# Routing of a mixture-of-experts step: choices and mask sums made per token tile during the out-projection, ranks from one sum of products, tile one-hots on POOL

## The chip, the cores and the metric

The kernel runs on one core of one Trainium2 chip. Its engines are TensorE (PE in the profile, PEld for its weight loads), VectorE (DVE), ScalarE (ACT), GpSimd (POOL) and SyncE (SP), which issues most DMAs. The metric is the device time of one execution in microseconds. Three runs of the kernel before took 1559.14, 1565.89 and 1566.51 us, median 1565.89 us.

## The reference

One decoder layer on 1024 prompt tokens and 32 sample tokens: a gMLP mixer and a sparse attention side by side, an output projection, a layer norm, and a mixture of 32 SwiGLU experts in 4 groups of 8. The part that matters here is the routing:

```python
gp = softmax(x @ w_group_router); g_sel = argmax(gp); g_w = gp[g_sel]
el = einsum('nd,dge->nge', x, w_expert_router)[:, g_sel]
top_p, top_e = top_k(softmax(el), 2)
wts = g_w * top_p / sum(top_p)
eid = g_sel * 8 + top_e                  # two experts for each token
order = argsort(eid)                     # tokens sorted by expert
hid = silu(ragged_dot(x[tok], w_gate, sizes)) * ragged_dot(x[tok], w_up, sizes)
y = segment_sum(ragged_dot(hid, w_down, sizes) * wts[order])
```

## The kernel before

The work is a row of blocks. Between two blocks all engines meet. Inside a block each engine has its own list of instructions, written out by hand, and semaphores between the engines. Three blocks matter.

**The out-projection block** (from L1350) walks over nine token tiles in the order `DT`: prompt tiles 0 to 6, then the tile of 32 sample tokens, then prompt tile 7. Steps are counted n = 0 to 8 below. In step n PE multiplies the tile by the output weights (L1453), then turns the router logits of step n-2 back to token rows (L1408), then transposes and multiplies the normed tile of step n-1 (L1390, L1400). DVE takes the product (L1604), adds the residual (L1607), makes statistics (L1608 to L1610), normalises (L1618) and makes `h2`, the experts' input (L1627, L1628). POOL makes 1/sqrt of the variance (L1542, L1544) and, once `h2` is there, `x1` of the tile with two operations over 1024 elements (L1549, L1551); in the last step DVE does these two itself (L1631, L1632). ACT empties PSUM, the logits too (L1484). In steps 0 to 3 DVE also does parts of the sample attention's top-k and softmax. It waits for nothing else before it takes the next product.

**The routing block** (from L1699). SP issues the six weight loads of experts 0 and 1, 2 MB each (L1704). DVE makes the choices for all nine tiles at once, in operations over [128, 9 tiles, ...]: maximum, one-hot (the function `one_hot`, four operations), the chosen group's logits, two times maximum and one-hot, the masks `mk` and their sum `msum` (L1729 to L1748). PE multiplies `msum` by the constant `before` (who stands earlier in the tile) and by `ones` (counts of each tile), L1812 and L1813. Meanwhile DVE makes the weights of the two choices (L1751 to L1756). Then it adds the tiles' counts one after the other (L1761, nine times), makes the ranks (L1762), how many extra slots of 96 rows each expert needs (L1764 to L1768), and for each of the two choices rank, base and expert (L1772, L1773), slot tile and position (L1774 to L1782). At last it makes 18 pairs of one-hots, `onepos` over 128 positions and `onetile` over 55 slot tiles (L1788, L1789). PE multiplies each pair into one sum (L1816), which is the list of tokens by slot. DVE copies it to `tokens` (L1799).

**The expert block.** POOL gathers 96 token rows of `h2` for each slot by `tokens` (L1943, indirect DMA); PE transposes them (L1886), runs gate and up (L1894) and down (L1903). SP loads the weights of expert e+2 when PE has finished with those of expert e (L1922). DVE first makes 18 diagonal matrices of the weights (L2068) for the last block, then its part of the experts. The routing makes 40 steps of this loop in these data.

## Time and profile before

| | us |
|---|---|
| median of three runs | 1565.89 |
| the profiled execution | 1561.62 |
| its span | 1559.4 |
| PE busy | 1414.2 |
| DVE busy | 570.0 |
| ACT busy | 372.2 |
| POOL busy | 326.5 |
| mean GB/s over the span | 241 |

The span is what the trace shows; the profiled execution's own time is 2.2 us longer. Busy times are sums over all stages, so PE's 91% does not tell what a single stage waits for. In the page's 40 slices of 39 us, PE falls to 7 and 2 tenths in slices 19 and 20, where the out-projection ends and the routing block stands. There the granted clock of PE falls too.

### The profile page before, as it was taken

To read this page: it belongs to the slowest core of one execution; us is meant where nothing else is said; L and a number is where in the kernel's file an instruction comes from. 1 tells how busy PE (TensorE), PEld (TensorE's weight loads), DVE (VectorE), ACT (ScalarE), POOL (GpSimd) and SP (SyncE) were. 2 spreads that over 40 slices of the span, in tenths; PEclk is the share of its full clock that TensorE was granted. 3 is DMA by queue.
4 is the path that set the end of the run, shared out by engine and by line. 5 is a ranking of instruction groups with operands and counts; after the bars stand their busy time and mean duration, and the time that the engine had idled before them with its cause. 6 is when DMAs were issued, how large, how long until landed. Compare 5 with 4: busy or idle time off the path is not lost. (4 is left out here: it accounts for less than half of the span.)

```text
span 1559.4 us, 25014 instructions
## 1 busy us (share of the span) xinstructions
PE 1414.2 (91%) x9464; PEld 671.2 (43%) x9464; DVE 570.0 (37%) x1266; ACT 372.2 (24%) x827; POOL 326.5 (21%) x495
## 2 busy tenths in 40 slices
PE   5989999999999899997289999999999999999955
PEld 2644444444466644453234444444444444444421
DVE  1246999970355448435810111011111011100129
ACT  1334555311466431111011111111111111111114
POOL 0217544596200014322000000000000000000037
PEclk8999999999899999998589999999999999999978
DMA  8808211221121163301869999999999999999845
GB/s 316 308 17 274 67 62 61 88 88 61 29 79 40 46 188 109 108 29 53 333 239 388 378 405 406 405 403 407 407 403 400 407 407 405 397 402 397 317 150 197
DMA packets 96366, 377.30 MB, mean 242 GB/s; under 512 B 19567, under 2 KB 37039, under 8 KB 82988
## 3 DMA queue, kind: packets, MB, share of 16 engines
q1 hardware_dynamic: 72924, 319.15, 53.0%
q10 hardware_dynamic: 16384, 32.52, 6.1%
q0 software_dynamic: 6992, 24.78, 5.1%
q8 instruction: 39, 0.64, 0.2%
q14 instruction: 27, 0.22, 0.0%
HBM read 340.59 MB, written 35.81 MB: 241 GB/s over the span
## 5 line engine op out<-in xcount | busy, mean ns | idle before, releaser
L1894 PE MATMUL psum<-wgu,xgT 128*32 128x256 f32 (+1 forms) x3840 | 428.7, 453 | 5.5 <-DMA wgu<-in_w_up_dram 4.6
L1894 PEld LDWEIGHTS psum<-wgu,xgT 128*32 128x32 f32 (+1 forms) x3840 | 170.6, 119 | 261.4 <-issue 212.3
L678 PE MATMUL psum<-w_sb,mixT 128*128 128x512 f32 x512 | 232.2, 607 | 10.4 <-ACT u L873 8.0
L1903 PE MATMUL psum<-wd,hidT 128*32 128x256 f32 (+1 forms) x1920 | 220.7, 454 | 0.0
L678 PEld LDWEIGHTS psum<-w_sb,mixT 128*128 128x128 f32 x512 | 96.6, 194 | 135.1 <-issue 113.5
L1943 POOL DMA_INDIRECT xg<-h_dram,tokens x33 | 30.4, 922 | 548.1 <-PE psum L1886 499.6
L1903 PEld LDWEIGHTS psum<-wd,hidT 128*32 128x32 f32 (+1 forms) x1920 | 79.7, 118 | 127.5 <-issue 101.0
L2057 DVE TENSOR_TENSOR hid<-silu,psum 128x256 f32<-128x256 f32 x40 | 16.9, 422 | 282.7 <-ACT silu L2003 282.7
L1453 PE MATMUL psum<-w_o,mixT 128*128 128x512 f32 x256 | 111.6, 594 | 1.1 <-PEq L1165 1.1
L980 DVE TENSOR_SCALAR_CACHE_REDUCE above<-bias,cand 128x384 int8<-128x384 f32 (+3 forms) x128 | 108.3, 846 | 4.6
L2003 ACT ACTIVATE silu<-psum 128x256 f32<-128x256 f32 x40 | 15.4, 384 | 325.5 <-PE psum L1894 325.5
L1453 PEld LDWEIGHTS psum<-w_o,mixT 128*128 128x128 f32 x256 | 48.1, 190 | 60.8 <-issue 60.8
L2078 DVE COPY yy<-psum 128x256 f32<-128x256 f32 x32 | 13.6, 424 | 157.5 <-PE psum L1903 157.5
L2059 DVE TENSOR_TENSOR hid<-silu,psum 128x128 f32<-128x128 f32 x40 | 11.5, 288 | 123.4 <-ACT silu L2005 123.4
L2166 PE MATMUL psum<-y,diag 128*128 128x512 f32 (+1 forms) x72 | 33.9, 626 | 22.3 <-DMA y<-ys_dram,slot 22.3
L1886 PE MATMUL psum<-const,xg 96*128 96x96 f32 x328 | 42.6, 273 | 11.6 <-DMA xg<-h_dram,tokens 11.6
L795 ACT ACTIVATE prob<-prob,nmin 128x128 f32<-128x128 f32 (+7 forms) x64 | 48.7, 766 | 0.0
L896 ACT ACTIVATE near<-bias,cand 128x768 int8<-128x768 f32 x32 | 29.9, 935 | 70.3 <-DVE cand L987 68.6
L1886 PEld LDWEIGHTS psum<-const,xg 96*128 96x128 f32 x328 | 40.0, 205 | 11.7 <-DMA xg<-h_dram,tokens 11.7
L2028 ACT ACTIVATE yy<-psum 128x512 f32<-128x512 f32 x32 | 19.1, 597 | 105.1 <-PE psum L1903 105.1
L633 PE MATMUL psum<-w_idx,mixT 128*128 128x324 f32 (+1 forms) x144 | 43.2, 455 | 0.0
L600 PE MATMUL psum<-const,prob 128*128 128x128 f32 x288 | 41.7, 284 | 0.9 <-ACT qT L916 0.2
(375 smaller groups left out, 1597.9 us busy)
## 6 DMA issues: line engine op xcount, KB each, us to landing
wgu<-in_w_gate_dram SPq DMA_DIRECT2D x40, 2048.0 KB, 17.7
wgu<-in_w_up_dram SPq DMA_DIRECT2D x40, 2048.0 KB, 22.7
wd<-in_w_down_dram SPq DMA_DIRECT2D x40, 2048.0 KB, 23.3
ada_b<-in_w_ada_dram ACTq DMA_DIRECT2D x16, 1024.0 KB, 4.9
ys_dram<-yy ACTq DMA_DIRECT2D x80, 128.0 KB, 8.4
ys_dram<-zero SPq DMA_DIRECT2D x22, 384.0 KB, 4.7
ada_a<-in_w_ada_dram SPq DMA_DIRECT2D x4, 2048.0 KB, 15.7
w_sb<-in_w_in_dram SPq DMA_DIRECT2D x4, 2048.0 KB, 10.1
```

What stands on the lines that cost most here:

```text
L600: last = nc.tensor.transpose(bank[BTB[n % 3]][:, col:col + P], src, c("ident"))
L633: last = nc.tensor.matmul(bank[2 + n % 2][0:r, 0:IDX_W], mixT[:, k, t * P:t * P + r], w_idx[:, k, :], start=(k == 0), stop=(k == DC - 1))
L678: last = nc.tensor.matmul(bank[2 + n % 2], mixT[:, k, t * P:(t + 1) * P], w_sb[:, k, n0:n0 + 512], start=(k == 0), stop=(k == DC - 1))
L795: s.activation(x, x, ACT.Exp, bias=nmin[:, e:e + 1], scale=-1.0, accum_out=den[:, e:e + 1]).then_inc(b_exp, 1)
L896: s.activation(near[:, n - ON_DVE, 0:(b + 1) * P], score_of(b), ACT.Sign, bias=cand[:, n:n + 1], scale=-1.0, accum_out=under[:, n:n + 1]). ...
L980: then(v.tensor_scalar(above[:, 0:(t + 1) * P], score_of(t), cand[:, n:n + 1], 0.0, ALU.is_lt, ALU.add, accum_out=under[:, n:n + 1]))
L1453: last = nc.tensor.matmul(out[half], mixT[:, k, t * P:(t + 1) * P], w_o[:, k, half * 512:(half + 1) * 512], start=(k == 0), stop=(k == DC ...
L1886: last = nc.tensor.transpose(bank[1 if k < 4 else 7][:, (k % 4) * CAP:(k % 4 + 1) * CAP], x[:, k, :], c("ident", CAP)[:, 0:CAP])
L1894: last = nc.tensor.matmul(out[m * j:m * j + m, 0:2 * w], xgT[:, b, k, first:first + m], wgu[:, b, :, k, w * j:w * j + w], start=(k == 0), ...
L1903: last = nc.tensor.matmul(out[m * j:m * j + m, 0:w], hT(k), wd[:, b, k, w * j:w * j + w], start=(k == 0), stop=(k == KD - 1))
L1943: nc.gpsimd.indirect_dma_start(out=xg[:, e % 2, :], out_offset=None, in_=h2_dram[:, :], in_offset=bass.IndirectOffsetOnAxis(ap=tokens[0:CA ...
L2166: last = nc.tensor.matmul(bank[2 * (t % 4) + half][0:r, :], diag[0:r, k, t, 0:r], y[0:r, t % 4, half * 512:(half + 1) * 512], start=(k == ...
```

## The change

Five parts.

1. A new DVE function `route(m)` makes the choices of one tile in 21 operations (23 for the sample tile): `gs`, group one-hot, chosen group's logits, two one-hots, `ex`, masks, `msum`, and a running sum `cum` of the masks. It is called at the end of step n >= 2 for m = n - 2, and twice more after the last step (for steps 7 and 8). `one_hot` now takes three operations, with scalars read per partition.
2. The routing block no longer makes choices. PE starts with three products at once: `before` times `msum` and `ones` times `cum` into one sum, which is the rank, and `ones` times the last `cum`, the totals.
3. DVE handles both choices in one operation each, over [128, 2, 9, ...]; the nine adds, the rank add and one or two small steps are gone.
4. The 18 `onetile` go from DVE to POOL, with a semaphore of their own; DVE makes the 18 `onepos` in a row, and the slot numbers after them.
5. The six operations for the weights go to the head of DVE's part of the expert block, ahead of the 18 diagonal matrices.

```diff
+                    def one_hot(dst, x, top, n, scratch):
+                        then(v.scalar_tensor_tensor(out=scratch, in0=x, scalar=top, in1=c("first")[:, 0:n], op0=ALU.is_equal, op1=ALU.mult))
+                        then(v.tensor_reduce(pm[:, :], scratch, AX, ALU.max))
+                        then(v.tensor_scalar(dst, scratch, pm[:, 0:1], None, ALU.is_equal))
+
+                    def route(m):
+                        t = DT[m]
+                        G, E = logit[:, t, 0:NG], logit[:, t, NG:NG + NE].rearrange("p (g e) -> p g e", g=NG)
+                        dve.wait_ge(d_lte, m + 1)
+                        then(v.tensor_reduce(gmax[:, :], G, AX, ALU.max))
+                        then(v.tensor_scalar(gs[:, t, :], G, gmax[:, 0:1], None, ALU.subtract))
+                        one_hot(ohg[:, 0:NG], G, gmax[:, 0:1], NG, gpri[:, 0:NG])
...
+                        then(v.tensor_tensor(picked, E, of_group, ALU.mult))
+                        then(v.tensor_reduce(el[:, :], picked.rearrange("p g e -> p e g"), AX, ALU.add))
+                        then(v.tensor_reduce(m1[:, :], el[:, :], AX, ALU.max))
+                        one_hot(oh[0][:, :], el[:, :], m1[:, 0:1], EPG, pri[:, :])
+                        then(v.scalar_tensor_tensor(out=el[:, :], in0=oh[0][:, :], scalar=NEG_INADM, in1=el[:, :], op0=ALU.mult, op1=ALU.add))
...
+                        then(v.tensor_tensor(msum[:, t, :], mk[:, 0, t, :], mk[:, 1, t, :], ALU.add))
+                        after = DT[m + 1] if m + 1 < TA else TA
+                        then(v.tensor_tensor(cum[:, after, :], cum[:, t, :], msum[:, t, :], ALU.add))
...
+                        if n >= 2:
+                            route(n - 2)
+                    for m in (TA - 2, TA - 1):
+                        route(m)
...
-                    for t in range(TA):
-                        then(v.tensor_tensor(base[:, t + 1, :], base[:, t, :], bank[3][:, t * NE:(t + 1) * NE], ALU.add))
...
+                    def picked(dst, x):
+                        then(v.tensor_tensor(prod2[:, :, :, :], mk[:, :, :, :], x, ALU.mult))
+                        then(v.tensor_reduce(dst, prod2[:, :, :, :], AX, ALU.add))
...
+                @block.gpsimd
+                def _(pool):
+                    pool.wait_ge(e_tile, 1)
+                    for k in range(2):
+                        for t in range(TA):
+                            nc.gpsimd.tensor_scalar(onetile[:, k * TA + t, :], c("iota")[:, 0:SLOTS + 1], tile_of[:, k, t:t + 1], c("token")[:, t:t + 1],
+                                                    ALU.is_equal, ALU.mult).then_inc(e_onet, 1)
...
-                    nc.tensor.matmul(bank[3][:, 0:TA * NE], c("ones"), m, start=True, stop=True).then_inc(e_pre, 1)
+                    nc.tensor.matmul(bank[2][:, 0:TA * NE], c("before"), flat(msum[:, :, :]), start=True, stop=False)
+                    nc.tensor.matmul(bank[2][:, 0:TA * NE], c("ones"), flat(cum[:, 0:TA, :]), start=False, stop=True).then_inc(e_pre, 1)
+                    nc.tensor.matmul(bank[3][:, 0:NE], c("ones"), cum[:, TA, :], start=True, stop=True).then_inc(e_pre, 1)
                     for n in range(2 * TA):
-                        pe.wait_ge(e_one, 2 * n + 2)
+                        pe.wait_ge(e_one, n + 1)
+                        pe.wait_ge(e_onet, n + 1)
```

On DVE, at the end of step 7 (the 32 sample rows) and the start of step 8, there stands before (`h_5139` is `h2`):

```order
L1618 TENSOR_SCALAR z<-z,mv 32x1024
L1625 TENSOR_TENSOR h_5139<-z,ln_g 32x1024
L1626 TENSOR_TENSOR h_5139<-h_5139,ln_b 32x1024
L1627 TENSOR_TENSOR h_5139<-h_5139,scale_s 32x1024
L1628 TENSOR_TENSOR h_5139<-h_5139,shift_s 32x1024
L1604 TENSOR_TENSOR z<-psum,gate_5143 128x1024
```

The product of step 8 is the next thing after `h2` of step 7. In the changed kernel the same place begins so (`route(5)`, its first eleven operations):

```order
L1676 TENSOR_TENSOR h_5139<-h_5139,shift_s 32x1024
L1616 TENSOR_REDUCE gmax<-logit 128x1
L1617 TENSOR_SCALAR gs<-logit,gmax 128x4
L1608 SCALAR_TENSOR_TENSOR gpri<-logit,gmax,const 128x4
L1609 TENSOR_REDUCE pm<-gpri 128x1
L1610 TENSOR_SCALAR ohg<-gpri,pm 128x4
L1621 TENSOR_TENSOR prod<-logit,ohg 128x32
L1622 TENSOR_REDUCE el<-prod 128x8
L1623 TENSOR_REDUCE m_5170<-el 128x1
L1608 SCALAR_TENSOR_TENSOR pri<-el,m_5170,const 128x8
L1609 TENSOR_REDUCE pm<-pri 128x1
L1610 TENSOR_SCALAR oh_5164<-pri,pm 128x8
```

All 21 operations of a tile now stand between `h2` of one step and the product of the next.

On DVE in the routing block before, from PE's counts to the first slot steps (`k` = 0):

```order
L1761 TENSOR_TENSOR base<-base,psum 128x32 x9
L1762 TENSOR_TENSOR rank<-psum,base 128x288
L1764 TENSOR_TENSOR over<-base,const 128x320
L1765 TENSOR_REDUCE extra<-over 128x32
L1766 SCALAR_TENSOR_TENSOR incl<-const,extra 128x32
L1767 TENSOR_TENSOR ebase<-incl,extra 128x32
L1768 TENSOR_SCALAR ebase<-ebase 128x32
L1772 TENSOR_TENSOR prod<-mk,rank 128x288
L1773 TENSOR_REDUCE rr<-prod 128x9
L1772 TENSOR_TENSOR prod<-mk,ebase 128x288
L1773 TENSOR_REDUCE eb<-prod 128x9
```

At the same place in the changed kernel:

```order
L1764 TENSOR_TENSOR over<-psum,const 128x320
L1765 TENSOR_REDUCE extra<-over 128x32
L1766 SCALAR_TENSOR_TENSOR incl<-const,extra 128x32
L1767 SCALAR_TENSOR_TENSOR ebase<-incl,extra 128x32
L1757 TENSOR_TENSOR prod<-mk,psum 128x576
L1758 TENSOR_REDUCE rr<-prod 128x18
L1757 TENSOR_TENSOR prod<-mk,ebase 128x576
L1758 TENSOR_REDUCE eb<-prod 128x18
L1772 TENSOR_TENSOR ge<-rr,const 128x180
L1773 TENSOR_REDUCE jj<-ge 128x18
L1774 SCALAR_TENSOR_TENSOR pos_of<-jj,rr 128x18
```

Before, PE's counts were followed by nine adds, a rank add and two rounds of nine-wide operations; now one round over both choices stands there. On POOL the 18 tile one-hots stand after its last operation of the out-projection block:

```order
L1560 TENSOR_TENSOR mv<-mv,const 128x1
L1366 UNCONDITIONAL_BRANCH
L1796 UNCONDITIONAL_BRANCH
L1801 TENSOR_SCALAR onetile<-const,tile_of 128x55 x18
L1736 UNCONDITIONAL_BRANCH
```

Before, POOL had no instruction in the routing block.

## Rows read from the trace of the kernel before

**Rows 1.** Windows: us, busy PE, PEld, DVE, ACT, POOL, PEclk, DMA share, GB/s.
```profile
764.00:768.00 4.00, 3.41 (x16) 3.41 (x17) 3.97 (x20) 0.00 (x0) 0.00 (x0) 0.50 1.00 411
...
1202.00:1254.00 52.00, 51.58 (x463) 22.33 (x461) 5.66 (x15) 6.41 (x15) 2.74 (x3) 1.00 1.02 405
```

**Rows 2.** Timeline of PE: start us, us, operation [idle before, releaser].
```profile
747.15 1.33 PE L1812 MATMUL psum<-msum,const 128*128 128x288 f32 x2 [8.71 <-DVE msum L1748]
...
764.59 7.93 PE L1816 MATMUL psum<-onetile,onepos 128*128 128x55 f32 x36 [15.16 <-DVE onetile L1789]
784.08 1.54 PE L1886 MATMUL psum<-const,xg 96*128 96x96 f32 x8 [11.56 <-DMA xg<-h_dram,tokens]
```

**Rows 3.** Timeline of DVE, steps 6 to 8 and the routing block.
```profile
701.03 1.23 DVE L1628 TENSOR_TENSOR h<-h,shift 128x1024 f32<-128x1024 f32 x1
708.84 1.21 DVE L1604 TENSOR_TENSOR z<-psum,gate_s 32x1024 f32<-32x1024 f32 x1 [6.58 <-PE psum L1474]
...
718.40 1.21 DVE L1628 TENSOR_TENSOR h<-h,shift_s 32x1024 f32<-32x1024 f32 x1
722.77 1.23 DVE L1604 TENSOR_TENSOR z<-psum,gate 128x1024 f32<-128x1024 f32 x1 [3.16 <-PE psum L1453]
...
732.60 1.22 DVE L1632 TENSOR_TENSOR mixT<-mixT,ln_b 128x1024 f32<-128x1024 f32 x1
738.98 0.19 DVE L1729 TENSOR_REDUCE gmax<-logit 128x9 f32<-128x36 f32 x1 [5.16 <-PEq L1350]
...
749.58 0.09 DVE L1759 MEMSET base<- 128x32 f32 x1 [1.27 <-PE psum L1813]
...
773.87 0.22 DVE L1799 CAST tokens<-psum 128x55 int32<-128x55 f32 x1
```

**Rows 4.** Groups of DVE by shape: busy us, mean ns of one.
```profile
L1761 DVE TENSOR_TENSOR base<-base,psum 128x32 f32<-128x32 f32 x9 | 1.7, 187 | 0.3
L1772 DVE TENSOR_TENSOR prod<-mk,rank 128x288 f32<-128x288 f32 x2 | 0.9, 458 | 0.1
L1773 DVE TENSOR_REDUCE rr<-prod 128x9 f32<-128x288 f32 x2 | 0.9, 454 | 0.1
L1777 DVE TENSOR_TENSOR eb<-eb,jj 128x9 f32<-128x9 f32 x2 | 0.3, 170 | 0.1
L1294 DVE TENSOR_SCALAR relw<-psum,wrow 128x4 f32<-128x4 f32 x1 | 0.2, 210 | 0.0
```

**Rows 5.** Timeline of POOL after step 7's `h2`.
```profile
719.69 2.34 POOL L1549 TENSOR_TENSOR z<-z,ln_g 32x1024 f32<-32x1024 f32 x1 [5.91 <-DVE h L1628]
722.10 2.34 POOL L1551 TENSOR_TENSOR z<-z,ln_b 32x1024 f32<-32x1024 f32 x1
```

**Rows 6.** Timeline of DVE in the search for the top-k, operations over 6 elements.
```profile
294.80 1.19 DVE L983 TENSOR_TENSOR miss<-under,const 128x6 f32<-128x6 f32 x1
296.02 0.17 DVE L984 SCALAR_TENSOR_TENSOR miss<-miss,cand 128x6 f32<-128x6 f32 x1
296.22 1.12 DVE L985 TENSOR_TENSOR low<-low,miss 128x6 f32<-128x6 f32 x1
```

**Rows 7.** Timeline of POOL in the same microseconds.
```profile
294.70 1.26 POOL L564 TENSOR_TENSOR vg<-vg,aln_g 128x512 f32<-128x512 f32 x1
296.05 1.27 POOL L565 TENSOR_TENSOR vg<-vg,aln_b 128x512 f32<-128x512 f32 x1
```

**Rows 8.** Groups of POOL by shape, the two ends for a short one-input operation.
```profile
L2152 POOL TENSOR_SCALAR rstd<-rstd 128x1 f32<-128x1 f32 x8 | 6.0, 749 | 6.7 <-ACT dev L2183 6.4
L533 POOL COPY idx_nat<-idx_nat 128x64 f32<-128x64 f32 x8 | 1.9, 237 | 0.5
```

**Rows 9.** DMA issues at 776.2 us: count, us to landing.
```profile
xg<-h_dram,tokens POOLq DMA_INDIRECT x1, 7.8
```

**Rows 10.** DMA issues from 838 to 890 us: count, us to landing.
```profile
xg<-h_dram,tokens POOLq DMA_INDIRECT x3, 12.1
```

**Rows 11.** DMA issues at 741.9 us: the last of the six weight loads.
```profile
wd<-in_w_down_dram SPq DMA_DIRECT2D x1, 2048.0 KB, 30.2
```

More of the change, by code:

```diff
@@ L1735, in _ @@
-                    then(v.tensor_reduce(el[:, :, :], prod[:, :, :, :].rearrange("p t g e -> p t e g"), AX, ALU.add))
-                    for k in range(2):
-                        then(v.tensor_reduce(m12[:, k, :], el[:, :, :], AX, ALU.max))
-                        one_hot(oh[k][:, :, :], el[:, :, :], m12[:, k, :], EPG, first, pri[:, :, :])
-                        if k == 0:
-                            then(v.scalar_tensor_tensor(out=el[:, :, :], in0=oh[0][:, :, :], scalar=NEG_INADM, in1=el[:, :, :],
-                                                        op0=ALU.mult, op1=ALU.add))
@@ L1764, in _ @@
-                    then(v.tensor_tensor(over[:, :, :], bc(base[:, TA, :].unsqueeze(2), P, NE, NSTEP), bc(c("steps").unsqueeze(1), P, NE, NSTEP), ALU.is_gt))
+                    def picked(dst, x):
+                        then(v.tensor_tensor(prod2[:, :, :, :], mk[:, :, :, :], x, ALU.mult))
+                        then(v.tensor_reduce(dst, prod2[:, :, :, :], AX, ALU.add))
+                    experts = c("iota")[:, 0:NE].unsqueeze(1).unsqueeze(1)
+                    picked(ei[:, :, :], bc(experts, P, 2, TA, NE))
@@ L1765, in _ @@
+                    dve.wait_ge(e_pre, 2)
+                    total = bank[3][:, 0:NE]
+                    then(v.tensor_tensor(over[:, :, :], bc(total.unsqueeze(2), P, NE, NSTEP), bc(c("steps").unsqueeze(1), P, NE, NSTEP), ALU.is_gt))
                     then(v.tensor_reduce(extra[:, :], over[:, :, :], AX, ALU.add))
                     then(v.tensor_tensor_scan(incl[:, :], c("ones")[:, 0:NE], extra[:, :], 0.0, ALU.mult, ALU.add))
[L1767 removed]
@@ L1784, in _ @@
-                    then(v.tensor_copy(slot[:, :, :], slot_f[:, :, :]))
+                    then(v.scalar_tensor_tensor(out=ebase[:, :], in0=incl[:, :], scalar=float(NE - 1), in1=extra[:, :], op0=ALU.add, op1=ALU.subtract))
+                    rank = bank[2][:, 0:TA * NE].rearrange("p (t e) -> p t e", e=NE)
+                    picked(rr[:, :, :], bc(rank.unsqueeze(1), P, 2, TA, NE))
+                    picked(eb[:, :, :], bc(ebase[:, :].unsqueeze(1).unsqueeze(1), P, 2, TA, NE))
+                    limits = c("steps").unsqueeze(1).unsqueeze(1)
@@ new lines, in _ @@
+                    then(v.tensor_tensor(ge[:, :, :, :], bc(rr[:, :, :].unsqueeze(3), P, 2, TA, NSTEP), bc(limits, P, 2, TA, NSTEP), ALU.is_ge))
+                    then(v.tensor_reduce(jj[:, :, :], ge[:, :, :, :], AX, ALU.add))
+                    then(v.scalar_tensor_tensor(out=pos_of[:, :, :], in0=jj[:, :, :], scalar=-float(CAP), in1=rr[:, :, :], op0=ALU.mult, op1=ALU.add))
+                    then(v.tensor_tensor(eb[:, :, :], eb[:, :, :], jj[:, :, :], ALU.add))
+                    then(v.tensor_tensor(ei[:, :, :], ei[:, :, :], eb[:, :, :], ALU.subtract))
@@ L1786, in _ @@
+                    then(v.scalar_tensor_tensor(out=ei[:, :, :], in0=jj[:, :, :], scalar=0.0, in1=ei[:, :, :], op0=ALU.is_equal, op1=ALU.mult))
+                    v.tensor_tensor(tile_of[:, :, :], ei[:, :, :], eb[:, :, :], ALU.add).then_inc(e_tile, 1)
                     for k in range(2):
@@ L2065, in _, with then @@
                     n_extra = count_extras(dve)
+                    done = [0]
+                    def then(ins):
+                        done[0] += 1
+                        ins.then_inc(f_wt, 1)
+                        dve.wait_ge(f_wt, done[0])
+                    then(v.tensor_reduce(gsum[:, :], gs[:, :, :], AX, ALU.add))
+                    then(v.reciprocal(gw[:, :], gsum[:, :]))
+                    then(v.tensor_scalar(pw[:, :], ex[:, :], 1.0, None, ALU.add))
+                    then(v.reciprocal(pw[:, :], pw[:, :]))
+                    then(v.tensor_tensor(weight[:, 0, :], gw[:, :], pw[:, :], ALU.mult))
+                    then(v.tensor_tensor(weight[:, 1, :], weight[:, 0, :], ex[:, :], ALU.mult))
                     for k in range(2):
```

111 lines of the change are left out of this document (37 added, 74 removed).

## The prediction

> **What bounds the kernel now.** I read the windows by stretch first, then PE's timeline around the routing block, then DVE's and POOL's in the same stretch. In the expert block PE is busy 51.58 of 52 us while the 16 DMA engines are as full as they get, at 405 GB/s [rows 1]. The change touches nothing of that loop, so its 40 steps only begin earlier or later, and their end moves with them. What can move is the start of the first expert: PE's transposes at 784.08, released by the gather [rows 2]. Ahead of it stands one chain: DVE's step 8, the logits of that step, DVE's routing block from 738.98 to 774.09 (773.87 + 0.22), with PE inside it twice, then the gather [rows 2, 3]. All that I price is how this chain gets shorter or longer. Two reserves lie beside it: DVE waits 5.16 us for the last logits before the routing block, and waits for PE's product 6.58 us before step 7 and 3.16 us before step 8 [rows 3].
>
> **Cost of one operation.** A DVE operation over 9 elements takes 0.170 us, over 32 elements 0.187, over 288 elements 0.458 (a reduction 0.454) [rows 4]. So it costs about 0.16 us and 1.05 ns for each element. With a scalar read per partition even 4 elements take 0.210 [rows 4]. Where an operation waits for the one before, 0.035 us come on top: 294.80 + 1.19 ends at 295.99 and the next starts at 296.02 [rows 6]. Cutting a batch of nine tiles into nine single ones therefore saves next to nothing for each operation.
>
> **The price of `route`.** 21 operations: 5 over 32 elements at 0.187 + 0.035 = 1.11 us; the strided reduction over 32, which no row shows, I take at 0.26 (bounds 0.22 and 0.49, as one over 32 and one over 288); 7 with a scalar per partition at 0.245 = 1.72; 8 others at 0.205 = 1.64. Sum 4.7 us; 5.2 for the sample tile, which has two more. The bounds for a whole tile: 4.2 if the scalar costs nothing, 5.3 if the strided and the broadcast forms cost more.
>
> **Where it waits for POOL.** As soon as `h2` is there, POOL starts its two operations over 1024 elements, 719.69 to 722.03 and 722.10 to 724.44 after step 7 [rows 5]. `route` starts in the same moment. In the search, a DVE operation over 6 elements, normally 0.17 us, took 1.19 and 1.12 and ended when POOL's operation ended (295.96 and 297.32); the one that fell in POOL's gap took 0.17 [rows 6, 7]. So a DVE operation with two inputs in SBUF stands still while POOL's runs. `route`'s second operation is caught by the first of POOL's two, the third slips through the gap, the fourth is a reduction with one input, and the fifth is caught by the second. When POOL is done, 4.8 us after `h2`, sixteen operations are left: 4.7 less 1.1 for the first five, 3.6 us. `route` in a step thus ends 8.4 us after `h2`, not 4.7. The Trainium skill (GPSIMD Engine Reference, Key points) says that GpSimd shares its SBUF interfaces with VectorE and contends with instructions in a 2-port mode or with two SBUF inputs; by that rule, rows 6 and 7 are what must happen, and it speaks against placing `route` there.
>
> **Steps 6 to 8.** Up to step 5 the slack holds the 8.4 us or loses a little of it ahead of PE's next product, which PE never waits for. In step 6 `h2` ends at 702.26; +8.4 = 710.7 against the product at 708.84: 1.9 us late [rows 3]. Step 7's `h2` then ends at 719.61 + 1.9 = 721.5, still before PE asks for it (722.8, after its last product). Its `route` ends at 729.9, against the product of step 8 taken at 722.77 before: +7.1 us on the chain, for here nothing is left to hide it [rows 3]. Step 8 ends at 733.82 + 7.1 = 740.9. Now POOL is idle, and three routes follow (steps 6, 7, 8): 4.7 + 5.2 + 4.7 = 14.6, to 755.5. The last logits come at 738.7 + 7.1 = 745.8 and are early. The meeting of the engines costs 0.3 us: the block starts at 755.8, where it was 738.98.
>
> **The routing block.** PE starts at once. Before, two products of 288 columns began at 747.15 and DVE went on at 749.58, 2.43 us [rows 2, 3]; a third small one adds 0.4. So DVE goes on at 755.8 + 0.1 + 2.8 = 758.7; its expert numbers (1.6 us) are hidden by that wait. Then fifteen operations to `tile_of`: two over 320 elements at 0.49, two over 32 at 0.22 and 0.19, four over 576 at 0.76, two over 180 at 0.34, five over 18 at 0.17 and 15 gaps: 6.5 us, to 765.2. The lists: POOL's first one-hot 0.3, then PE. Its 18 products took 7.93 us at a granted clock of 0.50, that is the 1.2 GHz level, and once it had started at 764.59 PE was busy all of the 3.41 us to 768 [rows 1, 2]. PE at that level is thus itself nearly the limit (7.93 / 18 = 0.44), and making the pairs faster buys almost nothing. Lists at 765.5 + 7.9 = 773.4, `tokens` 0.35 later, and 0.5 us for POOL and DVE in each other's way with the one-hots: 774.3. Before: 774.09. What the block saves, 35.1 - 18.5 = 16.6 us, is what the routes add: 7.1 + 14.6 less the 4.9 that they fill of the wait for logits.
>
> **POOL's one-hots** are not in the trace. A copy of 64 elements takes 0.237, one over 1 element in company of DVE 0.749 [rows 8]. At 0.24 to 0.44 each PE is the limit and the price is 0; at 0.749 they take 13.5 us and cost 5.3. I take 0.3, near the first row, as the size is the same, and keep both ends.
>
> **The first gather.** Before, it ran when the weight loads had ended (741.9 + 30.2 = 772.1) and landed in 7.8 us [rows 9, 11]. Now the six loads start 16.8 us later and end at about 789, and the gather from 776.4 on runs among them. Among other loads it took 12.1 from 838 to 890 [rows 10]; the bounds are -0.3 and +4.3, I take +1. The loads themselves are early enough: they land in the order of issue, and only the last, which expert 1 wants at the end of its step, is still on its way when expert 0 starts at 786.
>
> **The weights** (six operations, 1.3 us) and the diagonals run while the gather is on its way, in the ten us between `tokens` (774.09) and PE's first transposes (784.08): nothing. If that cover went, 1.3. The two exponentials on ACT cost nothing for the same reason.
>
> **Sum.** +0.2 for the chain, +1 for the gather, rounded up for what I may have left out: +1.5 us. The profiled execution took 1561.62 (span 1559.4 and 2.2 around it), so 1563.1 by its own scale; on the median of 1565.89 it would be 1567.4. The shown runs lie on both sides, and I put the forecast between the two, at 1565.
>
> A second rule of the Trainium skill (VectorE: DVE Perf Modes, The TRN2 errata) gives a table of 58 cycles and the element count for an operation, and warns of many small tiles. By the 58 cycles an operation over 8 elements would take 0.07 us as an estimate, a route 2.2, and the chain would be some 10 us shorter. The trace shows 0.170, so this gain is not there; the page itself says that the row under-predicts.
>
> **Rivals.**
> - The two engines don't hold each other up in `route` (a scalar operation over 4 elements may need no second port, and the gap may favour DVE). Then step 6's route ends at 707.0, in time, and step 7's at 719.61 + 4.7 = 724.3: +1.5 and not +7.1. The change is 5.6 better, -4.1: about 1561. Against it stand rows 6 and 7. Chance 0.15. With the lowest price of an operation (4.2 a route, 4.5 routes on the chain) another 2 us go.
> - Slower: POOL's one-hots become the limit. Past 0.44 us each, PE waits for POOL; at 0.749, +5.3: +6.8, about 1570 to 1572. For it: DVE's 18 position one-hots run at the same time, and hold POOL up as in rows 6 and 7 (from the other side). Against: DVE is through with its 18 in 4 us. Chance 0.15.
> - Slower too: the gather at 12.1 us as in rows 10. +4.8, about 1569. Chance 0.15.
> - The change doesn't shorten the block (PE's sums or the wide operations cost more than their length says): +3 or more, 1568. Chance 0.05.
> The forecast itself: 0.5, and 1560 to 1570 by itself.
>
> **Range and chances.** 1554 (the first rival, a run as low as 1559.14) to 1574 (the second, on the highest run). A measurement of this kernel tells about 0.5%, 7.8 us, from no change; the shown runs lie 0.47% apart. Every case is nearer than that, so "same" holds most: 0.68. Faster by more: 0.14, from the first rival and the spread. Slower by more: 0.18, from the two slow ones together.
>
> **What would show it.** In the profile after: the time from step 7's `h2` to step 8's product (8.4 us; 4.7 says the first rival); the length of the three routes in a row (14.6); the routing block from its start to `tokens` (18.5, before 35.1); POOL's spacing of the 18 one-hots (under 0.44) and PE's 18 products (7.9 at the low clock); the first gather's landing (8.8); PE's first transposes at 785 to 786. The forecast is wrong if the block starts well before 750, or if the experts' loop itself takes another time.

## The result, and the profile after

The change makes the kernel a little slower. The changed kernel took 1567.68 us (median of 20 runs, 1563.23 to 1572.36), the kernel before 1561.22 (20 runs on the same chip, 1557.01 to 1568.33). The ratio is 1.0041, 95% interval 1.0026 to 1.0055: +6.4 us, between 4.1 and 8.6. The forecast was +1.5 us on the profile's scale, and 1565 us by itself. I had named 7.8 us as the least that a measurement tells; 20 runs of each resolve less.

The profiled execution took 1571.06 us, its span is 1569.2. Single executions differ by some us in stretches that no edit here touches: the anchor below lies between 668.6 and 676.4 us in the sixteen traces. So all times of places below count from one anchor, the first attention-value product of the out-projection block (674.4 us in the trace before, 672.7 after), so that what lies ahead of it falls out.

| us from the anchor | before | after | shift |
|---|---|---|---|
| DVE takes step 8's product | 48.4 | 56.6 | +8.2 |
| routing block starts | 64.5 | 82.7 | +18.1 |
| `tile_of` is there | 89.0 | 91.8 | +2.8 |
| `tokens` is there | 99.7 | 104.7 | +5.0 |
| PE's first transposes | 109.7 | 115.2 | +5.6 |
| expert 1 starts | 130.9 | 137.2 | +6.3 |

(Shifts are taken before rounding.) The last row agrees with the measured +6.4. The program behind it is as it was; in these two executions the rest took 754.1 and 759.4 us, and the sixteen traces spread from 751.8 to 766.1 there, so the spans of two traces can't be compared. First two windows of the changed kernel (columns as in [rows 1]): PE's list of tokens, and the loop.

```profile
765.52:777.12 11.60, 10.44 (x36) 8.99 (x36) 4.98 (x21) 0.00 (x0) 10.70 (x17) 0.50 1.02 427
1202.00:1254.00 52.00, 51.69 (x461) 22.20 (x455) 5.67 (x15) 6.40 (x15) 2.72 (x3) 1.00 1.02 406
```

In the loop PE is busy 51.69 of 52 us, as in [rows 1]. In the list of tokens 18 products that took 7.93 us before fill 11.60, with gaps (10.44 busy), and POOL is busy 10.70 of them.

PE's timeline of the changed kernel, against [rows 2]:

```profile
755.37 1.30 PE L1812 MATMUL psum<-msum,const 128*128 128x288 f32 x2 [10.87 <-PEq L1366]
756.46 1.16 PE L1813 MATMUL psum<-cum,const 128*128 128x288 f32 x2
757.42 0.47 PE L1814 MATMUL psum<-cum,const 128*128 128x32 f32 x2
765.52 3.65 PE L1818 MATMUL psum<-onetile,onepos 128*128 128x55 f32 x10 [7.63 <-DVE onepos L1781]
769.80 7.21 PE L1818 MATMUL psum<-onetile,onepos 128*128 128x55 f32 x26 [0.63 <-POOL onetile L1801]
787.92 1.54 PE L1889 MATMUL psum<-const,xg 96*128 96x96 f32 x8 [10.91 <-DMA xg<-h_dram,tokens]
790.16 12.98 PE L1897 MATMUL psum<-wgu,xgT 128*64 128x512 f32 x96 [0.70 <-ACT xgT L2002]
```

Its 18 products span 11.49 us (765.52 to 777.01) where they took 7.93, with a wait released by POOL's `onetile` between them. POOL's timeline, against [rows 5]:

```profile
720.43 2.34 POOL L1565 TENSOR_TENSOR z<-z,ln_g 32x1024 f32<-32x1024 f32 x1 [5.91 <-DVE h L1676]
722.85 2.33 POOL L1567 TENSOR_TENSOR z<-z,ln_b 32x1024 f32<-32x1024 f32 x1
...
764.58 11.64 POOL L1801 TENSOR_SCALAR onetile<-const,tile_of 128x55 f32<-128x55 f32 x18 [30.27 <-DVE tile_of L1778]
779.42 1.19 POOL L1946 DMA_INDIRECT xg<-h_dram,tokens  x1 [3.20 <-issue]
```

POOL makes the 18 one-hots in 11.64 us, 0.65 apart on average. The average hides two paces. The first five, the sixth, and the other twelve, with DVE's operation beside the sixth:

```profile
764.58 3.80 POOL L1801 TENSOR_SCALAR onetile<-const,tile_of 128x55 f32<-128x55 f32 x5 [30.27 <-DVE tile_of L1778]
```

```profile
768.35 1.31 POOL L1801 TENSOR_SCALAR onetile<-const,tile_of 128x55 f32<-128x55 f32 x1
```

```profile
768.33 0.88 DVE L1787 TENSOR_TENSOR below<-incl,const 1x704 f32<-1x704 f32 x1
```

```profile
769.64 6.58 POOL L1801 TENSOR_SCALAR onetile<-const,tile_of 128x55 f32<-128x55 f32 x12
```

Beside DVE's 18 `onepos` POOL needs 0.76 for each, beside DVE's operation with two inputs 1.31, and when DVE is out of the way 0.54 to 0.55. At 0.54 all 18 would take about 9.8 us, an estimate from the last twelve; so DVE's company makes about 1.9 of the 11.64. DVE's timeline from step 7's `h2` on, against [rows 3]:

```profile
719.14 1.21 DVE L1676 TENSOR_TENSOR h<-h,shift_s 32x1024 f32<-32x1024 f32 x1
720.28 0.14 DVE L1616 TENSOR_REDUCE gmax<-logit 128x1 f32<-128x4 f32 x1
720.45 2.35 DVE L1617 TENSOR_SCALAR gs<-logit,gmax 128x4 f32<-128x4 f32 x1
722.84 2.37 DVE L1608 SCALAR_TENSOR_TENSOR gpri<-logit,gmax,const 128x4 f32<-128x4 f32 x1
725.24 0.16 DVE L1609 TENSOR_REDUCE pm<-gpri 128x1 f32<-128x4 f32 x1
...
729.30 1.22 DVE L1652 TENSOR_TENSOR z<-psum,gate 128x1024 f32<-128x1024 f32 x1
...
738.85 1.23 DVE L1680 TENSOR_TENSOR mixT<-mixT,ln_b 128x1024 f32<-128x1024 f32 x1
739.99 0.15 DVE L1616 TENSOR_REDUCE gmax<-logit 128x1 f32<-128x4 f32 x1
...
754.62 0.19 DVE L1636 TENSOR_TENSOR cum<-cum,msum 128x32 f32<-128x32 f32 x1
...
764.29 0.18 DVE L1778 TENSOR_TENSOR tile_of<-ei,eb 128x18 f32<-128x18 f32 x1
764.38 3.61 DVE L1781 TENSOR_SCALAR onepos<-const,pos_of 128x128 f32<-128x128 f32 x18
...
777.12 0.21 DVE L1794 CAST tokens<-psum 128x55 int32<-128x55 f32 x1 [6.41 <-PE psum L1818]
```

The two operations over 4 elements at 720.45 and 722.84 end with POOL's two over 1024. Step 8's product is taken at 729.30, 8.95 us after `h2` (in step 6 it was 8.99). The three routes in a row last from 739.99 to 754.81, 14.8 us. `tokens` now waits for PE, which waits for POOL.

### The profile page after: what moved, and what is told of

Read it like the earlier page. It is cut to its first block and busy times, and to the rows that moved or that the text cites. A ratio compares the mean times of both kernels' runs of the same rounds, so it can differ in the third digit from the quotient of the medians.

```text
span 1569.2 us, 25179 instructions
## 1 busy us (share of the span) xinstructions
PE 1418.4 (90%) x9466; PEld 673.0 (43%) x9466; DVE 615.3 (39%) x1387; ACT 372.1 (24%) x827; POOL 336.0 (21%) x513
## 3 DMA queue, kind: packets, MB, share of 16 engines
q1 hardware_dynamic: 72924, 319.15, 52.7%
## 5 line engine op out<-in xcount | busy, mean ns | idle before, releaser
L2060 DVE TENSOR_TENSOR hid<-silu,psum 128x256 f32<-128x256 f32 x40 | 16.8, 421 | 285.9 <-ACT silu L2006 285.9
L2062 DVE TENSOR_TENSOR hid<-silu,psum 128x128 f32<-128x128 f32 x40 | 11.5, 287 | 123.5 <-ACT silu L2008 123.5
## 6 DMA issues: line engine op xcount, KB each, us to landing
wgu<-in_w_gate_dram SPq DMA_DIRECT2D x40, 2048.0 KB, 18.2
```

## The experiments

Each but e8, e9 and e14 was timed in alternation with the kernel before, and the ratio is to it, with its 95% interval. Of e8, e9 and e14 there is one execution, read by its trace alone. Beside the time by the ratio stands the shift of expert 1's start in the trace (us, against before; `tokens` and transposes counted from the anchor).

| | `tokens` | transposes | expert 1 | time by the ratio |
|---|---|---|---|---|
| before | 99.7 | 109.7 | | |
| changed | 104.7 | 115.2 | +6.3 | +6.4 |
| e1 | 102.3 | 113.1 | +3.6 | +3.3 |
| e2 | 102.8 | 113.8 | +4.0 | +3.9 |
| e3 | 96.3 | 106.7 | -1.7 | -3.9 |
| e4 | 100.5 | 112.0 | +3.1 | 0.0 |
| e5 | 100.6 | 114.3 | +6.0 | +5.8 |
| e6 | 89.8 | 103.6 | -6.3 | -5.0 |
| e7 | 92.3 | 103.8 | -4.7 | -6.2 |
| e10 | 89.8 | 96.2 | -12.7 | -4.7 |
| e11 | 89.8 | 96.3 | -12.8 | -12.6 |
| e12 | 99.7 | 106.1 | -3.0 | -4.2 |
| e13 | 104.6 | 115.9 | +6.5 | +5.9 |

### Where the routes stand, and who makes the one-hots

**e1** takes part 4 alone back: DVE makes the pairs.

```diff
                             v.tensor_scalar(onepos[:, k * TA + t, :], ...
+                            v.tensor_scalar(onetile[:, k * TA + t, :], c("iota")[:, 0:SLOTS + 1], tile_of[:, k, t:t + 1], ...
-                @block.gpsimd
-                        nc.gpsimd.tensor_scalar(onetile[:, k * TA + t, :], ...
```

> The changed kernel with its 18 tile one-hots back on DVE, in pairs with the position one-hots; all else as changed. Theory (POOL's one-hots are the limit of the lists): POOL took 11.64 us for 18, PE followed it, and tokens came 12.9 us after tile_of. With pairs on DVE every 0.41 us the lists are ready after about 8.3 us, and tokens after some 10.4, when DVE is through with its own small steps behind the pairs. So 2.4 us off the changed kernel. Rival (the first expert is held by its weights or by the gather among the weight loads, or by PE's low clock): tokens come earlier but the first expert's transposes stay at the same distance from the weight loads, and the time changes by less than 0.5 us.

Measured 1566.06 us, ratio 1.0021 [1.0002, 1.0041]; `tokens` 2.3 us earlier than in the changed kernel, as expected. PE's 18 products are back at 7.93 us in a piece, and end 4.0 us earlier; then DVE's own small operations behind the pairs end last. So the one-hots on POOL cost 4.0 us at PE and, against pairs on DVE, 2.3 at `tokens`.

**e2** calls `route` of steps 2 to 7 between the statistics and the normalising, where DVE waits for POOL anyway and POOL's two long operations haven't begun.

```diff
-                        if n >= 2:
+                        if n == TA - 1:
                             route(n - 2)
...
+                        if 2 <= n < TA - 1:
+                            route(n - 2)
                         dve.wait_ge(d_rs, n + 1)
                         then(v.tensor_scalar(zz, zz, mv[0:r, b, 0:1], ...
```

> The changed kernel with the route of a tile moved, in steps 2 to 7, from behind h2 to ahead of the normalisation, where POOL has only two operations over one element; in step 8 it stays where it was. Theory (POOL's two long operations hold route up, and in steps 6 and 7 that is on the chain): each route takes 4.7 us and not 8.9; h2 of step 7 comes some 3.8 us later than before the change, and step 8's product is taken at most 1 us late and not 8.3. POOL's operations for step 7 now run beside step 8's start on DVE and give back 1 to 3 us. So 5 us off the changed kernel (3.5 to 7). Rival (the 21 operations themselves are the cost, wherever they stand): 0 to 1 us off.

Missed: `tokens` only 1.8 us earlier than in the changed kernel, ratio 1.0025 [1.0004, 1.0045]. Step 8's product was taken 3.4 us earlier, but still 4.8 later than before (expected: at most 1 later). PE's timeline in e2 says why:

```profile
699.70 2.36 PE L1461 MATMUL psum<-w_o,mixT 128*32 128x512 f32 x20
701.98 0.25 PE L1424 MATMUL psum<-const,lgT 36*128 36x36 f32 x1
704.93 1.09 PE L1406 MATMUL psum<-const,h 128*128 128x128 f32 x8 [2.70 <-DVE h L1678]
706.76 3.43 PE L1416 MATMUL psum<-h2T,rw 128*36 128x128 f32 x16 [0.74 <-ACT h2T L1517]
```

The product of the 32 sample rows is short (3.64 us, against 14.00 for 128 rows), so PE asks for step 6's `h2` early and now waits 2.70 us for it. Its next 16 products take 3.43 us instead of 1.94: behind the wait the granted clock of 706 to 710 us was 0.62 on average, where it had been 1.00. Together that is 4.2 of the 4.4 us by which step 7's product comes later than before, and step 8's product ends at 52.7 instead of 48.3. The slack that I had counted on DVE was needed by PE. Of the 3.4 us won at step 8's product another 1.6 went in step 8, where POOL's two long operations of step 7 now run: DVE's addition of the residual took 2.33 us instead of 1.23, and the wait for POOL's 1/sqrt 1.51 instead of 1.00.

**e4** is both edits together.

> Both: the tile one-hots on DVE and route ahead of the normalisation. Theory: the two gains add up, 2.4 + 5 = 7.4 us off the changed kernel, 1 us less than before the change. Rival (both only move the start of an expert block that something else holds): no more than the larger of the two alone.

`tokens` 4.2 us earlier than in the changed kernel (1.8 + 2.3 from the two alone), 1563.02 us, ratio 1.0000 [0.9979, 1.0021]. The gains add; the sum is less than the 7.4 expected, because e2's part is.

**e9** shortens POOL's two operations over 1024 elements behind step 7's `h2` to one element each; `x1` of the sample rows is left out by it.

```diff
+                        if n == NSAMP:
+                            g.tensor_scalar(mv[0:r, b, 0:1], mv[0:r, b, 0:1], 1.0, None, ALU.mult).then_inc(d_pool, 1)
...
                         g.tensor_tensor(x1t, wide(z[0:r, b, :]), ...
```

> The changed kernel without POOL's two operations over 1024 elements in step 7 (x1 of the 32 sample rows is left out); two operations over one element stand in their place. Theory (POOL's long operations hold DVE's route up in full): the route of step 7 ends 4.7 to 4.9 us after its h2 and not 8.95, and step 8's product is taken 4.1 us earlier. The route of step 6, where POOL still has its two, keeps its 9 us. Rival (the wait is for something else, say the scalar reads): no change.

DVE's timeline in e9, at the place shown above:

```profile
718.27 0.14 DVE L1621 TENSOR_REDUCE gmax<-logit 128x1 f32<-128x4 f32 x1
718.45 0.23 DVE L1622 TENSOR_SCALAR gs<-logit,gmax 128x4 f32<-128x4 f32 x1
718.71 0.22 DVE L1613 SCALAR_TENSOR_TENSOR gpri<-logit,gmax,const 128x4 f32<-128x4 f32 x1
...
723.03 1.22 DVE L1657 TENSOR_TENSOR z<-psum,gate 128x1024 f32<-128x1024 f32 x1
```

The same two operations take 0.23 and 0.22 us instead of 2.35 and 2.37. Step 8's product is taken 4.3 us earlier (4.1 expected). This shows that POOL held DVE up, and that the route itself costs 4.7 (from `h2` to the product).

**e3** takes part 1 back and keeps the rest: the choices stand in the routing block again, in one batch.

```diff
-                        if n >= 2:
-                            route(n - 2)
-                    for m in (TA - 2, TA - 1):
-                        route(m)
...
+                    one_hot(ohgb[:, :, :], G, gmaxb[:, :], NG, first[:, 0:NG], gprib[:, :, :])
+                    then(v.tensor_tensor(prodb[:, :, :, :], E, bc(ohgb[:, :, :].unsqueeze(3), P, TA, NG, EPG), ALU.mult))
```

> The changed kernel with part 1 undone: the choices for all nine tiles at once at the head of the routing block as before the change, and the nine running sums after them; ranks from one sum of products, the wide operations and POOL's one-hots stay. Theory: the out-projection ends as before the change, 18 us earlier in the chain; the block takes 7.6 us of choices, 2.0 of running sums, then as changed: tokens about 31.9 us after the block's start, against 35.1 before the change and 22.0 changed. So 8 us off the changed kernel and some 3 less than before. Rival (the wide tail or the sums of products cost more than they save): tokens not earlier than before the change, 5 us off the changed kernel or less.

`tokens` 8.4 us earlier than in the changed kernel and 3.4 earlier than before; 1559.41 us, ratio 0.9975 [0.9955, 0.9995]. So parts 2 to 5 gain by themselves, and part 1 costs more than they bring: it shortens the routing block from 31.8 to 22.0 us, and lets it start 18.2 us later.

### What a one-hot costs on POOL

**e8** gives POOL one scalar per partition for the first nine one-hots and none for the other nine; the token numbers, and the multiplication by them, are left out by it.

```diff
-                            nc.gpsimd.tensor_scalar(onetile[:, k * TA + t, :], c("iota")[:, 0:SLOTS + 1], tile_of[:, k, t:t + 1], c("token")[:, t:t + 1],
-                                                    ALU.is_equal, ALU.mult).then_inc(e_onet, 1)
+                            if k == 0:
+                                nc.gpsimd.tensor_scalar(onetile[:, t, :], c("iota")[:, 0:SLOTS + 1], tile_of[:, 0, t:t + 1], None,
+                                                        ALU.is_equal).then_inc(e_onet, 1)
+                            else:
+                                nc.gpsimd.tensor_scalar(onetile[:, TA + t, :], c("iota")[:, 0:SLOTS + 1], float(t), None,
+                                                        ALU.is_equal).then_inc(e_onet, 1)
```

> The changed kernel with POOL's tile one-hots in two cheaper forms, to see what one costs: the nine of the first choice compare with a scalar per partition and multiply by nothing, the nine of the second compare with a constant. The lists are then not the tokens (the token numbers are left out), so the stretch after them tells nothing. Theory (a per-partition scalar costs POOL a read of its own): 0.57 us with two, about 0.4 with one, about 0.25 with none, near the 0.237 of a copy of 64 elements. Rival (the 55 elements or the comparison set it): 0.5 to 0.57 in all forms.

The groups of POOL by shape in e8 (busy us, mean ns of one):

```profile
L1802 POOL TENSOR_SCALAR onetile<-const,tile_of 128x55 f32<-128x55 f32 x9 | 5.3, 657 | 30.3 <-DVE tile_of L1778 30.3
L1805 POOL TENSOR_SCALAR onetile<-const 128x55 f32<-128x55 f32 x9 | 3.1, 349 | 0.5
```

Without a scalar one takes 0.349 us (0.25 was expected). These nine come when DVE's `onepos` are over; most of the nine with one scalar ran beside them, so the means 657 and 349 can't be compared. The shortest with one scalar took 0.417. With two scalars, in the changed kernel, the shortest took 0.563 and the median 0.574, for the same 55 elements. So the form costs some 0.2 us. The form with two scalars is also the one that multiplies, and no run tells the second scalar from the second operation.

**e5** shares the work: DVE makes the tile one-hots of the first choice, POOL those of the second.

```diff
+                            if k == 0:
+                                v.tensor_scalar(onetile[:, t, :], c("iota")[:, 0:SLOTS + 1], tile_of[:, 0, t:t + 1], ...
...
-                    for k in range(2):
+                    for k in range(1, 2):
```

> The changed kernel with the tile one-hots of the first choice (9) on DVE in pairs with its position one-hots, and those of the second (9) on POOL at the same time. Theory: PE at the low clock is then the limit of the lists (8.3 us behind tile_of, as in the first experiment), POOL's nine are ready after some 5.5 us, and DVE is through with its small steps after 8.7 us: tokens 9 us after tile_of, where the changed kernel took 12.9 and all 18 on DVE 10.5. So 3.8 us off the changed kernel. Rival (POOL and DVE hold each other up by turns, so that 27 operations on DVE beside 9 on POOL take as long as 36 on DVE): tokens 10.5 us or more after tile_of.

`tokens` came 8.8 us behind `tile_of` (12.9 in the changed kernel), as expected, but the transposes only 0.9 us earlier, and the time is 1567.0 us, ratio 1.0037 [1.0014, 1.0060]. What was won at the lists went into the gather.

**e6** builds on e5. `route` runs in steps 2 to 5 alone, where there is slack; the tiles of steps 4 to 6 are done in one batch behind step 8, those of steps 7 and 8 in another.

```diff
-                        if n >= 2:
+                        if 2 <= n <= 5:
                             route(n - 2)
-                    for m in (TA - 2, TA - 1):
-                        route(m)
+                    routes(4, 3, TA - 2)
+                    routes(7, 2, TA)
```

> As the experiment before it (tile one-hots split over DVE and POOL), and no route in steps 6 and 7: the choices of the tiles of steps 4, 5 and 6 are made three wide behind step 8's last operation, while its logits are on their way, and those of steps 7 and 8 two wide behind it. Steps 2 to 5 keep their routes. Theory: step 8's product is taken as early as before the change (0 and not 8.3 us late); two batches of some 5.9 us each, 11.8 and not 14.7 us; the routing block starts 7 us later than before the change (changed: 18), and tokens come some 10 us earlier than before the change, 15 earlier than changed. The time follows: 15 us off the changed kernel, 8 to 10 less than before. Rival (the experts' end is set by DMA and not by their start): the gain at tokens is there, and half of it or less reaches the end.

`tokens` 9.9 us earlier than before, transposes 6.0, time 1556.64 us, ratio 0.9968 [0.9948, 0.9987]: 5.0 us by the ratio, where 8 to 10 were expected. `tokens` came as expected, but the gather took 11.7 us instead of 7.8.

**e7** is e3 with the shared one-hots of e5.

> The choices of all nine tiles in one batch in the routing block, as in e3, and the tile one-hots shared: those of the first choice by DVE, those of the second by POOL, as in e5. Theory: the two gains add, since they lie one behind the other. Block start as before (64.5 us behind the first attention-value product), tile_of at 83.4 as in e3, tokens 8.9 us later (92.3, where e3 had 96.3 and after 104.7). The six weight loads start at 64.5 and take about 29.5 us, to 94: the gather, issued at 93, runs after them and not among them, so PE's first transposes follow the tokens by 10.4 us as in e3: 102.7. Expert 1 starts 22 us later, at 125 (before 130.9): -6 us in all. Rival (the gather takes the longer, the earlier the tokens come, whatever stands on the queues): 13.7 us from tokens to transposes as in e5, transposes at 106 and -2.5 us.

`tokens` at 92.3 as expected, transposes at 103.8, 1.1 later than expected; 1555.61 us, ratio 0.9960 [0.9941, 0.9979]. The two gains at the lists add. The gather, issued 3.1 us before the last weight load landed, took 9.3 us.

### What holds the first gather up

**e10** is e6 with expert 1's three weight loads, and with them the three vector loads behind, issued when the first gather has landed. **e11** holds back only its up and down weights, and the vectors. The edit of e10 (e11 has `[0:4]` and `[1:]` in place of `[0:3]` and `[0:]`):

```diff
-                    for e in range(2):
-                        for w, view, n in ((wg, wg_v, "g"), (wu, wu_v, "u"), (wd, wd_v, "d")):
-                            sp.dma_start(w[:, e, :, :], view[e]).then_inc(f_w[n][e], 16)
+                    for w, view, n in ((wg, wg_v, "g"), (wu, wu_v, "u"), (wd, wd_v, "d"), (wg, wg_v, "g1"))[0:3]:
+                        e = len(n) - 1
+                        sp.dma_start(w[:, e, :, :], view[e]).then_inc(f_w[n[0]][e], 16)
...
+                    sp.wait_ge(f_x[0], 16)
+                    for w, view, n in ((wg, wg_v, "g"), (wu, wu_v, "u"), (wd, wd_v, "d"))[0:]:
+                        sp.dma_start(w[:, 1, :, :], view[1]).then_inc(f_w[n][1], 16)
                     sp.dma_start(vec2["gate2"][:, :], ...
```

> As e6 (routes of steps 2 to 5 only, the other five tiles in two batches, one-hots shared), but SP issues expert 1's three weight loads (6 MB) only when the first gather has landed. Theory: in e6 the gather is held up by the loads beside it, 13.8 us from tokens to the first transposes where 10.0 were enough when the loads had ended. Expert 0's three loads end 15 us after the block's start, 3 us before the tokens, so the gather runs alone: transposes 10.0 us behind the tokens, at about 99.8 (e6 103.6), expert 1 at 121 and -4 us against e6, -9 against before. Expert 1's loads start at 98 and end at 113 to 115, 6 us before they are wanted. Rival A: the gather is slow for another reason (13.8 stays), 0 against e6. Rival B: transposes come earlier but expert 1 waits for its weights, its start is not earlier than 124, 0 against e6 again, with the wait shown ahead of expert 1's gate and up products.

> As e10, but only expert 1's up and down weights (4 MB) are held back until the first gather has landed; its gate weights are loaded with expert 0's. The four early loads end about 20 us after the block's start, 2 us after the tokens. Theory: the gather meets only the last 2 MB of them, 10.5 us from tokens to transposes, 0.5 later than e10 and 3.3 earlier than e6: -3.3 us against e6. Rival A (gather slow for another reason): as e6. Rival B (expert 1 waits for its weights): here it waits less than in e10, since 2 MB less are behind, so e11 would be faster than e10.

The gather of e10, in POOL's and PE's timeline:

```profile
760.44 1.18 POOL L1991 DMA_INDIRECT xg<-h_dram,tokens  x1 [4.46 <-issue]
```

```profile
764.70 1.54 PE L1931 MATMUL psum<-const,xg 96*128 96x96 f32 x8 [6.66 <-DMA xg<-h_dram,tokens]
```

By the DMA issues it landed in 4.2 us, where e6's took 11.7 and that of the kernel before 7.8 [rows 9]. The transposes come at 96.2, 7.5 us earlier than in e6 and not 3.8: what I had taken for an undisturbed gather was none. In e11 the first gather landed in 4.4 us, though the last of the four early weight loads landed only 3 us after its issue. Expert 1 starts at 118.2 in e10 and 118.1 in e11, without a wait for its weights (the rival B is out). e11 measured 1550.25 us (six runs), ratio 0.9919 [0.9890, 0.9948], the fastest kernel here; -12.8 us in the trace, -12.6 by the ratio. e10 measured 1553.75, ratio 0.9970 [0.9945, 0.9994], less than its trace says. Why its runs spread from 1547.43 to 1567.35 stays open. In the profiles PE's waits for up weights add up to 1.8 us (e2) to 13.3 us (e7) among kernels with the same loop, and those single profiles can't tell chance from an effect of the edit.

**e12** is the kernel before with one added line, **e13** the changed kernel with the same, **e14** e6 with it:

```diff
+                    sp.wait_ge(f_x[0], 16)
                     sp.dma_start(vec2["gate2"][:, :], mod_dram[0, 5 * D:6 * D].partition_broadcast(P)).then_inc(x_st, 16)
```

> The kernel before, with one edit: SP issues the three vector loads at the head of the expert block (1.5 MB: gate2, ln2_g, ln2_b) only when the first gather has landed, where it issued them 0.25 to 1.1 us behind the gather. Theory V (these vectors hold the gather up, since in e10 and e11, where they came behind it, the gather landed in 4.2 to 4.6 us, and in the kernel before, whose weight loads have ended by then, in 7.8): gather 4.4 us, PE's first transposes 6.4 to 6.6 us behind the tokens instead of 10.0, expert 1 starts 3.4 us earlier, the kernel 3.4 us faster (ratio 0.998). Rival W (only the weight loads in flight hold a gather up): no change here, since they ended 4 us before the gather is issued; 10.0 us from tokens to transposes and a ratio of 1.

> The changed kernel with the same single edit: the three vector loads behind the first gather. In it the six weight loads (started at 82.7, some 29.5 us long) still run for about 5 us when the gather is issued at 107. Theory V (vectors alone): the gather lands in 4.4 us instead of 8.5, transposes 6.5 us behind the tokens, -4 us. Theory V+W (both hold it): the gather's rows share the queues with what is left of the weights, and land about when those end or soon after, 6 to 7.5 us; -1 to -2.5 us. Rival W (weights alone): 8.5 us stays, no change.

> e6 with the same single edit, a look at the trace alone. In e6 the gather was issued 9.4 us before the six weight loads ended and landed in 11.6 us; in e10, with neither vectors nor expert 1's weights beside it, in 4.2. Theory V: 4.4 us here. Theory V+W: between the two, since 9.4 us of weights are still ahead of it: 8 to 10 us. Rival W: 11.6.

DMA issues of the first gather in e12, e13 and e14 (count, us to landing):

```profile
xg<-h_dram,tokens POOLq DMA_INDIRECT x1, 4.2
```

```profile
xg<-h_dram,tokens POOLq DMA_INDIRECT x1, 9.2
```

```profile
xg<-h_dram,tokens POOLq DMA_INDIRECT x1, 11.4
```

In the kernel before it was the vector loads: 7.8 [rows 9] becomes 4.2, and the time 1558.13 us, ratio 0.9973 [0.9955, 0.9992], -4.2 us against 3.0 to 3.6 in the trace. In the other two the vectors were not what counted: with them gone, 9.2 us against 8.5, and 11.4 against 11.7. There the weight loads were still in flight for 13.2 and 18.0 us after the gather's issue (I had expected 5 and 9.4). e13's ratio is 1.0038 [1.0018, 1.0058], as the changed kernel's. Neither single cause explains all three, and where both loads stood beside the gather I had expected more from taking one away (6 to 7.5 us in e13, 8 to 10 in e14). In these traces the gather of 96 rows is slow beside either load, and taking the vectors away helped only in e12, where the weight loads had ended. What in the DMA engines makes it slow no run shows. The second gather is issued 1.5 us behind the first in all of them, so no first gather here ran with nothing beside it.

## Why the prediction was wrong

- **The step that failed: "POOL's one-hots ... I take 0.3", which gave them a price of 0.** They took 0.65 each (11.64 / 18; 0.54 without DVE's company, 0.76 beside its `onepos`), above the 0.44 at which PE starts to wait, and PE's lists took 11.5 us instead of 7.9. From `tile_of` to `tokens` it is 12.9 us against 9.1 in the working, +3.8 us of the 4.8 that were missed at `tokens`; the other 1.0 was there at `tile_of`. The mechanism stood there as the second rival, with its threshold, at a chance of 0.15 and +5.3; its reason, DVE's work at the same time, makes about 1.9 us of POOL's 11.64, and the pace of the form by itself the rest. I had picked the copy over 64 elements [rows 8] since the size was the same; but that row reads no scalar per partition, and the row at 0.749 reads none either. A DVE row with such a scalar stood in [rows 4], and I had priced it on DVE alone. e1 shows that the one-hots on POOL held PE; e8 shows what the form costs.
- **"The third slips through the gap": wrong, +0.6 us in step 6 and again in step 7.** Both operations, the one at 720.45 and the one at 722.84, ended with POOL's. I had read the gap of [rows 6, 7], where an operation found POOL between two. Here POOL's next one started at 722.85, in the same moment. That DVE stands still was right, and e9 shows it. The rule of the Trainium skill that I had set beside it (GPSIMD Engine Reference, Key points) agrees with the trace for the operation at 722.84, which has two inputs in SBUF. The one at 720.45 has one, and falls under the rule only if it ran in a 2-port mode, which no run here shows. Step 8's product came 8.2 us later, 7.1 were predicted.
- **The price of a route was right.** Three in a row 14.8 us (14.6 predicted), one alone 4.7 (4.7 predicted). The start of the block moved by 18.1 against 16.8, its length to `tile_of` 9.1 against 9.4.
- **The first gather: the right size for a wrong reason.** It took 8.5 us against 7.8, +0.6 before rounding, where I had taken +1. I had called the 7.8 a gather that "ran when the weight loads had ended" and so alone. It ran beside 1.5 MB of vectors. Without weights and vectors beside it it takes 4.2 (e10, e12). So the loads beside it cost the changed kernel 4.3 us where the vectors had cost 3.6, and that the two are nearly the same is luck.
- **Left out: +0.7 us** in expert 0's first products, 12.98 us against 12.27. Windows of the kernel before, then of the changed kernel (columns as in [rows 1]):

```profile
785.00:790.00 5.00, 4.30 (x14) 1.60 (x15) 0.56 (x1) 1.77 (x2) 0.91 (x1) 0.54 0.35 94
790.00:795.00 5.00, 5.00 (x28) 1.62 (x28) 0.00 (x0) 0.00 (x0) 0.00 (x0) 1.00 0.00 0
```

```profile
790.00:795.00 5.00, 4.84 (x12) 1.66 (x14) 0.06 (x1) 1.28 (x1) 0.64 (x1) 0.52 1.03 386
795.00:800.00 5.00, 5.00 (x34) 1.76 (x34) 0.00 (x0) 0.38 (x1) 0.00 (x0) 1.00 0.18 52
```

  Before, the products began at 786.32 and the clock rose from the 1.2 to the 2.4 GHz level by 790; after, they began at 790.16 and it rose by 795. From the mean clocks 0.54 and 0.52 it rose at about 789.6 and 794.8 (an estimate), so the products ran 3.3 and 4.6 us at half speed. The 1.3 or 1.4 us more make 0.7. No run isolates it.
- **The sum.** +5.0 at `tokens` (+0.2 predicted), +5.6 at the transposes, +6.3 at expert 1, and +6.4 measured. The forecast of 1565 was put between two scales and below the median of 1565.89 shown for the kernel before, although its own sum said +1.5; read as a ratio it said a little faster, and that was the wrong way. On the median of 1561.22, as measured over 20 runs, +1.5 would have been 1562.7. That 1565 lies only 2.7 us from 1567.68 is luck: the median of the kernel before had come down by 4.7.
- **The rivals.** "The two engines don't hold each other up": out (e9). "The gather at 12.1": not in the changed kernel (8.5), but in e5 and e6, where `tokens` come 18 us after the loads start, it took 11.5 and 11.7. "The change doesn't shorten the block": out, 22.0 us against 35.1. "POOL's one-hots become the limit": true. It put the change at +6.8 with 0.749 for each; 0.65 were measured, and the other misses (1.0 us at `tile_of`, 0.7 in expert 0) make that number look better than it is.

## What to carry to other kernels

Before small operations are moved to POOL, compare its price for the very form (scalars per partition, not only the element count) with the pace of whoever consumes them. Small operations put into DVE's slack right behind an event that starts POOL can stand still for the whole of POOL's operations (here 4.3 us, e9). Bulk loads that aren't needed yet should be held back until a gather on the critical path has landed; to issue them behind it isn't enough, since in the kernel before the vectors were issued 0.25 us behind it and it took 7.8 us. One line for that gave the kernel before 0.27% (e12). Holding back weights too, with fewer routes in the steps and shared one-hots, gave 0.8% (e11).

## What the runs showed of the hardware

- A one-hot over 55 elements on POOL took 0.349 us without a scalar per partition, at least 0.417 with one (e8), and at least 0.563, in the median 0.574, with two and a multiplication (changed kernel). Beside DVE's `onepos`, operations with one input, the last form took 0.76 apart.
- The POOL operation that ran beside DVE's `below`, two inputs and 0.88 us, took 1.31.
- A DVE operation over 4 elements, with one input and a scalar, stood still for the whole of a POOL operation (2.35 us instead of 0.23), and so did the next one, with two inputs (2.37 instead of 0.22).
- A gather of 96 rows of 4 KB, with a second one 1.5 us behind it, landed in 4.2 us with no other load in flight (e10, e12), in 7.8 beside 1.5 MB of vectors, and in 8.5 to 11.7 with weight loads in flight for 13 us and more. With the last 3 us of one weight load beside it, and no vectors, it took 4.4 (e11).
